# The first microseconds of a two-layer encoder step: zeros multiplied ahead of x, token squares moved to GpSimd, copies of x redistributed

## The chip, the core and the metric

The kernel runs on one core of one Trainium2 chip. The metric is device time in microseconds, the median of several runs. The engines are named as in the profile: PE is TensorE, PEld its weight load, ACT ScalarE, DVE VectorE, POOL GpSimd, SP SyncE.

## What is computed

A prompt of 256 tokens and a sample of 64 go through two layers of the same form; width 1024, inner width 2816. The weights are fp32.

```
def rmsnorm(x, g):
    y = xf * lax.rsqrt(jnp.mean(xf * xf, axis=-1, keepdims=True) + EPS)
    return y * g
def swiglu(x, w_gate, w_up, w_down):
    return (jax.nn.silu(x @ w_gate) * (x @ w_up)) @ w_down
for l in range(DEPTH):
    x = x + 0.5 * swiglu(rmsnorm(x, norm_ffn1[l]), w_ffn1_gate[l], w_ffn1_up[l], w_ffn1_down[l])
    m, st = token_mix(rmsnorm(x, norm_mix[l]), w_in[l], ...)   # DeltaNet, band attention, retention
    x = x + m
    x = x + 0.5 * swiglu(rmsnorm(x, norm_ffn2[l]), w_ffn2_gate[l], w_ffn2_up[l], w_ffn2_down[l])
y = rmsnorm(x, norm_final)
```

What matters here is the very first part: rmsnorm of x in layer 0, and the first gate and up products of the first swiglu.

## The kernel before

All 320 tokens stand side by side in the free dimension, and the model width is cut into eight blocks of 128 (k = 0 to 7, "eighths"). An fp32 product is made of three products of halves: each weight tile `raw` is split into a high part `whi` (ScalarE, a copy that rounds) and a low part `wlo` (VectorE, raw minus high part), and x times its norm gain likewise into `hh` and `hl`. For each block TensorE multiplies whi by hh, whi by hl and wlo by hh (L697 to L699 in `products`).

Weights come in units of 128 x 2048 by DMA from SyncE into three slots of `raw`; `whi` and `wlo` have two slots. Unit 0 is the first gate unit, unit 1 the first up unit, unit 2 the next gate unit. A slot of `raw` is loaded again once the unit's low part is made (`lo_done`). A unit's high part waits for the products of the unit two before it (`unit_used`). Every engine runs its own program in order, and semaphores tie them.

The opening: SyncE loads x token by token (`tok`) and units 0 to 2; ScalarE loads the identity and the parameter rows. When all of x has landed, TensorE transposes it, three transposes for each k, into PSUM bank k (L793). Then, for each k:

- ScalarE makes hh from the bank (L1243) and the eighth k of unit 0's high part (L1247). Ahead of k = 0, behind k = 2 and behind k = 5 it also squares and sums one tile of tokens (L1235, `token_squares`), and at the end takes Ln and Exp of the three sums (L1251, L1253).
- VectorE makes hl from the bank (L1617), copies the bank into `xT` (L1609, `copy_x`, counted by `x_in`) and makes the eighth k of unit 0's low part (L1603, `first_lo_part`).

TensorE starts unit 0's products when banks 0 and 1, into which they go, have been copied (`x_in` at 2), and then follows eighth by eighth (`first_ready`). Unit 1's high part (L1127) comes on ScalarE behind Exp, in one piece; its low part (L1516) on VectorE in one piece. Unit 1's products go into banks 2 and 3. Ahead of its eighth k = 3 TensorE does `token_statistics`: it transposes the parameter rows into banks 6 and 7 and spreads the tokens' factors, which GpSimd has put on diagonals (L555), over all partitions. ScalarE copies the result (`rstd`, L1196) and only then makes unit 2's high part; VectorE scales the gate by it (L1578) and then makes unit 2's low part.

`pT` is a buffer of 128 x 512 used much later by the attention; `tmp` is the working buffer for squares.

Of the kernel before, what the change touches and what calls it, by code (L numbers as in the profile page):

```python
# [31 lines left out]
P = 128  # L32
# [196 lines left out]
def build(nc, x_prompt, x_sample, state_gdn, state_conv, cache_k, cache_v, state_ret, norm_ffn1, w_g1, w_u1, w_d1,  # L229
# [4 lines left out]
    with ctx:  # L234
# [137 lines left out]
        token_rs = sem("token_rs")  # L372
        spread_rs = sem("spread_rs")
# [28 lines left out]
        x_in = sem("x_in")  # L402

# [129 lines left out]
        def _(pool):  # L533
# [17 lines left out]

            pool.wait_ge(ident_loaded, 16)
# [130 lines left out]
        def _(pe):  # L683
            def products(layer, u, i, nk, nb, hi, lo, banks, k0=0, start=True, stop=True, before=None, slot=None):

                if layer or u:
                    pe.wait_ge(lo_done, layer * UNITS + 4 * i + u + 1 + RAW)
                s, width = u % SPLIT, nb * P
                for k in range(nk):  # L690
                    if before:
                        before(k)
                    for b in range(nb):
                        out = psum[:, banks[b], 0:T]
                        at = k * width + b * P
                        wh, wl = whi[:, s, at:at + P], wlo[:, s, at:at + P]
                        pe.matmul(out, wh, hi[:, k0 + k, :], start=start and k == 0, stop=False)  # L697
                        pe.matmul(out, wh, lo[:, slot[k] if slot else k0 + k, :], start=False, stop=False)  # L698
                        mm = pe.matmul(out, wl, hi[:, k0 + k, :], start=False, stop=stop and k == nk - 1)  # L699
                mm.then_inc(unit_used, 1)  # L700
# [14 lines left out]
            def token_statistics():  # L715

                pe.wait_ge(par_loaded, PAR_LOADS * 16)
                pe.wait_ge(x_in, KD)
                for m in range(DEPTH):
                    mm = turn(psum[:, 6 + m, 0:NPAR], parrow[:, m, :])  # L720
                mm.then_inc(par_turned, 1)
                key = ("stat", 0)
                for t, (c0, _, L) in enumerate(TILES):
                    pe.wait_ge(spread_rs, t + 1)
                    mm = pe.matmul(small(key)[:, c0:c0 + L], C("ones", L), tmp[0:L, t, 0:L], start=True, stop=True)
                fill(mm, key)

# [7 lines left out]
            def ffn_products(layer, u0, f, ready, stat):  # L735
# [4 lines left out]
                def gate_up(n, i):  # L740
# [10 lines left out]
                    else:  # L751
                        pe.wait_ge(*S("product", NJ * f + 2 * i + n))
                    products(layer, u + 1, i, KD, 2, hh, hl, (2 - 2 * f, 3 - 2 * f),
                             before=(lambda k: token_statistics() if k == 3 else None) if opening else None)
# [40 lines left out]

            pe.wait_ge(ident_loaded, 16)
# [318 lines left out]
        def _(act):  # L1115
# [58 lines left out]
            def ffn(layer, u0, f, stat, norm, me):  # L1174
# [14 lines left out]
                for n in range(NJ):  # L1189
                    split_hi(layer, u0 + 2 * n + 1)  # L1190
# [41 lines left out]

            def token_squares(t, L):

                A(tmp[0:L, 4:8, 0:256], quarters_of(tok[0:L, t, :]), ACT.Square, accum_out=rs[0:L, t:t + 1]  # L1235
                  ).then_inc(token_rs, 1)
                act.wait_ge(token_rs, t + 2)

            token_squares(0, P)
            act.wait_ge(par_turned, 2)  # L1240
            for k in range(KD):
# [7 lines left out]
                if k in (2, 5):  # L1249
                    token_squares(k // 2, TILES[k // 2][2])  # L1250
# [254 lines left out]
        def _(dve):  # L1505
# [39 lines left out]
            def ffn(layer, u0, f, norm, me):  # L1545
# [19 lines left out]
                for n in range(NJ):  # L1565
# [3 lines left out]
                    split_lo(layer, u + 1)  # L1569
                    if n:  # L1570
                        act_lo_of(n - 1)
                    else:
                        if layer == 0 and f == 0:
                            dve.wait_ge(par_turned, 3)
                            me.do(V.tensor_copy(par_all[:, :, :], psum[:, 6:6 + DEPTH, 0:NPAR]))
                        dve.wait_ge(*S("rstd_done", 1 + 2 * f))
# [18 lines left out]

            me = Engine(dve, "dve_step")
# [9 lines left out]
            def copy_x(k):  # L1606
# [3 lines left out]
                dve.wait_ge(x_in, k + 1)  # L1610

            dve.wait_ge(par_turned, 1)
            V.tensor_copy(par_all[:, 0, 0:KD], psum[:, 7, 0:KD]).then_inc(par_turned, 1)
            dve.wait_ge(par_turned, 2)
            for k in range(KD):
# [3 lines left out]
                copy_x(k)  # L1619
# [329 lines left out]
```

## Time and profile before

| | |
|---|---|
| median of 3 runs | 1400.56 us (1400.49 to 1400.96) |
| span of the profiled execution | 1399.9 us |
| PE busy | 1373.7 us, 98% of the span |
| DVE, ACT, POOL busy | 58%, 48%, 9% |
| DMA | 191.02 MB, 136 GB/s |

The span is from the first to the last instruction of one execution; what lies around it is in the median and not in the span. Busy time of TensorE counts pipelined products with their ends, so that it is no measure of its speed. A timeline row gives start, duration, engine, line and operands, and in brackets the idle time ahead of it with the instruction that ended it.

### The profile page before, as it was taken

What the parts mean: (1) busy time and instruction counts of PE and PEld (TensorE: products, weight loads), DVE (VectorE), ACT (ScalarE), POOL (GpSimd) and SP (SyncE); (2) the same over time, 40 slices, a digit from 0 to 9 for tenths busy, and PEclk for the clock granted to TensorE, in tenths of its full rate; (3) what the DMA queues carried; (4) which work ended last, traced back from release to release, by engine and by line L of the source; (5) the groups of instructions that cost most, each with busy time, mean ns of one, the idle gap of its engine ahead of it and who ended that gap; (6) DMA issues with size and microseconds to landing.
All of it is one profiled execution on the core that took longest, in us unless ns stands there. A gap on an engine that the chain in (4) does not pass through costs nothing.

```text
span 1399.9 us, 27240 instructions
## 1 busy us (share of the span) xinstructions
PE 1373.7 (98%) x11479; PEld 1336.5 (95%) x11479; DVE 813.0 (58%) x990; ACT 673.5 (48%) x837; POOL 128.1 (9%) x186
## 2 busy tenths in 40 slices
PE   6999999999999999999999999999999999999997
PEld 5999999998998999999999999999989899999997
DVE  4655544588766555554455555456878665555432
ACT  5333433377677533333343333335767754333333
POOL 0200001040003200000120000012200031000010
PEclk9999999999999999999999999999999999999999
DMA  6744445532223444435565443554422334444452
GB/s 195 236 149 149 127 140 158 163 120 81 74 92 106 144 150 150 150 112 145 166 190 187 148 146 110 154 157 149 121 63 83 102 116 139 148 148 142 127 147 72
DMA packets 228306, 191.02 MB, mean 136 GB/s; under 512 B 4077, under 2 KB 225686, under 8 KB 228214
## 3 DMA queue, kind: packets, MB, share of 16 engines
q1 hardware_dynamic: 225360, 181.94, 42.7%
q0 software_dynamic: 2416, 7.55, 1.9%
q8 instruction: 64, 1.05, 0.3%
q10 hardware_dynamic: 438, 0.25, 0.1%
q14 instruction: 28, 0.23, 0.0%
HBM read 185.71 MB, written 5.59 MB: 137 GB/s over the span
## 4 chain that ended last, share of the span: by engine, by line
PE 95%; ACT 2%; DVE 2%; DMA 1%; issue 1%; SPq 0%; DVEq 0%; ACTq 0%
PE psum L697 22%; PE psum L698 22%; PE psum L699 22%; PE psum L842 6%; PE psum L844 5%; PE psum L843 5%; PE psum L788 2%; PE psum L793 1%; DVE wlo L1516 1%; ACT whi L1127 1%; PE psum L859 1%; DMA raw<-in_w_ffn_gate 1%; PE psum L861 1%; PE psum L860 1%; PE psum L888 1%; PE psum L940 1%
## 5 line engine op out<-in xcount | busy, mean ns | idle before, releaser
L1127 ACT ACTIVATE whi<-raw 128x2048 fp32r<-128x2048 f32 (+1 forms) x155 | 262.7, 1695 | 541.7 <-PE psum L699 525.8
L1516 DVE TENSOR_TENSOR wlo<-raw,whi 128x2048 fp32r<-128x2048 f32 (+1 forms) x155 | 313.1, 2020 | 225.7 <-ACT whi L1127 225.6
L697 PE MATMUL psum<-hh,whi 128*128 128x320 f32 x1408 | 436.5, 310 | 2.7 <-DVE wlo L1516 2.3
L698 PE MATMUL psum<-hl,whi 128*128 128x320 f32 x1408 | 435.5, 309 | 0.0
L699 PE MATMUL psum<-hh,wlo 128*128 128x320 f32 x1408 | 435.4, 309 | 0.0
L697 PEld LDWEIGHTS psum<-hh,whi 128*128 128x128 f32 x1408 | 264.7, 188 | 4.6 <-DVE wlo L1516 2.5
L698 PEld LDWEIGHTS psum<-hl,whi 128*128 128x128 f32 x1408 | 264.7, 188 | 0.1
L699 PEld LDWEIGHTS psum<-hh,wlo 128*128 128x128 f32 x1408 | 264.7, 188 | 0.0
L697 PE MATMUL psum<-act_hi,whi 128*128 128x320 f32 x704 | 217.9, 309 | 0.0
L698 PE MATMUL psum<-act_lo,whi 128*128 128x320 f32 x704 | 217.4, 309 | 0.0
L699 PE MATMUL psum<-act_hi,wlo 128*128 128x320 f32 x704 | 217.4, 309 | 0.0
L842 PE MATMUL psum<-hh,whi 128*128 128x320 f32 x496 | 162.6, 328 | 0.0
L844 PE MATMUL psum<-hh,wlo 128*128 128x320 f32 x496 | 153.2, 309 | 0.0
L843 PE MATMUL psum<-hl,whi 128*128 128x320 f32 x496 | 153.1, 309 | 0.0
L698 PEld LDWEIGHTS psum<-act_lo,whi 128*128 128x128 f32 x704 | 132.4, 188 | 0.0
L697 PEld LDWEIGHTS psum<-act_hi,whi 128*128 128x128 f32 x704 | 132.4, 188 | 0.0
L699 PEld LDWEIGHTS psum<-act_hi,wlo 128*128 128x128 f32 x704 | 132.4, 188 | 0.0
L842 PEld LDWEIGHTS psum<-hh,whi 128*128 128x128 f32 x496 | 93.2, 188 | 5.7 <-issue 2.7
L843 PEld LDWEIGHTS psum<-hl,whi 128*128 128x128 f32 x496 | 93.3, 188 | 1.5 <-issue 0.5
L844 PEld LDWEIGHTS psum<-hh,wlo 128*128 128x128 f32 x496 | 93.1, 188 | 0.0
L1529 DVE TENSOR_TENSOR wlo<-raw,whi 128x1024 fp32r<-128x1024 f32 x66 | 80.9, 1225 | 16.9 <-ACT whi L1136 15.1
L1136 ACT ACTIVATE whi<-raw 128x1024 fp32r<-128x1024 f32 x66 | 69.9, 1060 | 38.7 <-PE psum L844 37.1
(338 smaller groups left out, 1432.9 us busy)
## 6 DMA issues: line engine op xcount, KB each, us to landing
raw<-in_w_ffn_gate SPq DMA_DIRECT2D x44, 1024.0 KB, 5.4
raw<-in_w_ffn_up SPq DMA_DIRECT2D x44, 1024.0 KB, 5.4
raw<-in_w_ffn_down SPq DMA_DIRECT2D x64, 704.0 KB, 4.7
raw<-in_w_in SPq DMA_DIRECT2D x30, 1024.0 KB, 5.4
raw<-in_w_out SPq DMA_DIRECT2D x8, 1024.0 KB, 5.3
bias_copies<-bias_row POOLq DMA_DIRECT2D x2, 768.0 KB, 6.5
tok<-in_x_prompt SPq DMA_DIRECT2D x2, 512.0 KB
bias<-bias_copies POOLq DMA_DIRECT2D x2, 512.0 KB, 5.3
```

Source lines behind the costliest of these rows:

```text
L697: pe.matmul(out, wh, hi[:, k0 + k, :], start=start and k == 0, stop=False)
L698: pe.matmul(out, wh, lo[:, slot[k] if slot else k0 + k, :], start=False, stop=False)
L699: mm = pe.matmul(out, wl, hi[:, k0 + k, :], start=False, stop=stop and k == nk - 1)
L788: mm = pe.matmul(bank[0:L, h * width:(h + 1) * width], lhs(h), rhs(h), start=True, stop=True)
L793: return pe.transpose(out, src, C("ident", n, n))
L842: pe.matmul(out, wh, hh[:, k, :], start=k == 0, stop=False)
L843: pe.matmul(out, wh, hl[:, k, :], start=False, stop=False)
L844: mm = pe.matmul(out, wl, hh[:, k, :], start=False, stop=k == KD - 1)
L1127: ins = A(whi[:, u % SPLIT, 0:n], raw[:, u % RAW, 0:n], ACT.Copy)
L1136: ins = A(whi[:, u % SPLIT, cols], raw[:, u % RAW, cols], ACT.Copy)
L1516: V.tensor_tensor(wlo[:, s, 0:n], raw[:, u % RAW, 0:n], whi[:, s, 0:n].bitcast(F32), ALU.subtract).then_inc(lo_done, 1)
L1529: ins = V.tensor_tensor(wlo[:, s, cols], raw[:, u % RAW, cols], whi[:, s, cols].bitcast(F32), ALU.subtract)
```

## The change

- TensorE multiplies a zeroed `pT` ten times (128 x 128 by 128 x 256, fp32) into bank 0 before it waits for x. VectorE zeroes `pT` first.
- The squares of the first two token tiles leave ScalarE. GpSimd multiplies both by themselves in one instruction of 2048 columns, and sums them by nine in-place additions that halve the width, and a last one. It does so as soon as x has landed. ScalarE keeps the third tile's squares, now behind unit 1.
- VectorE copies x only for k = 0 and 1 in the loop. ScalarE copies k = 2 and 3 (behind its eighths 4 and 5). VectorE copies k = 4 to 7 behind unit 1's low part.
- Unit 1's high and low parts are made in two halves of 1024 columns, the high part ahead of the last squares, Ln and Exp. TensorE starts unit 1 on the first half.
- The token statistics stand ahead of unit 1's eighth k = 4 instead of k = 3, and wait for six copies counted on `x_in`.

The diff, without the declarations of three semaphores (`token_sq`, `x_in_act`, `zeros_made`):

```diff
--- before.py
+++ after.py
...
@@ -549,6 +552,16 @@
                     pool.wait_ge(*S(src, k + 1))
                     me.do(pool.tensor_tensor(tmp[:, 0, 0:T], tmp[:, 0, 0:T], tmp[:, k, 0:T], ALU.add), dst)
 
+            pool.wait_ge(x_loaded, 64)
+            wide = tmp.rearrange("p k c -> p (k c)")[:, 0:2 * D_MODEL].rearrange("p (t c) -> p t c", t=2)
+            pool.tensor_tensor(wide, tok[:, 0:2, :], tok[:, 0:2, :], ALU.mult).then_inc(token_sq, 1)
+            pool.wait_ge(token_sq, 1)
+            n, done = D_MODEL // 2, 1
+            while n > 1:
+                pool.tensor_tensor(wide[:, :, 0:n], wide[:, :, 0:n], wide[:, :, n:2 * n], ALU.add).then_inc(token_sq, 1)
+                n, done = n // 2, done + 1
+                pool.wait_ge(token_sq, done)
+            pool.tensor_tensor(rs[:, 0:2], wide[:, :, 0], wide[:, :, 1], ALU.add).then_inc(token_rs, 2)
             pool.wait_ge(ident_loaded, 16)
             pool.wait_ge(token_rs, 6)
             for t, (_, _, L) in enumerate(TILES):
@@ -684,7 +697,9 @@
             def products(layer, u, i, nk, nb, hi, lo, banks, k0=0, start=True, stop=True, before=None, slot=None):
 
 
-                if layer or u:
+                if layer == 0 and u == 1:
+                    pe.wait_ge(first_lo, KD)
+                elif layer or u:
                     pe.wait_ge(lo_done, layer * UNITS + 4 * i + u + 1 + RAW)
                 s, width = u % SPLIT, nb * P
                 for k in range(nk):
@@ -715,7 +730,7 @@
             def token_statistics():
 
                 pe.wait_ge(par_loaded, PAR_LOADS * 16)
-                pe.wait_ge(x_in, KD)
+                pe.wait_ge(x_in, KD - 2)
                 for m in range(DEPTH):
                     mm = turn(psum[:, 6 + m, 0:NPAR], parrow[:, m, :])
                 mm.then_inc(par_turned, 1)
@@ -724,6 +739,14 @@
                     pe.wait_ge(spread_rs, t + 1)
                     mm = pe.matmul(small(key)[:, c0:c0 + L], C("ones", L), tmp[0:L, t, 0:L], start=True, stop=True)
                 fill(mm, key)
+
+            def opening_step(k):
+
+                if k == 0:
+                    pe.wait_ge(x_in_act, 2)
+                elif k == 4:
+                    pe.wait_ge(lo_done, 2 + RAW)
+                    token_statistics()
 
             def statistics(i, summed, n):
 
@@ -751,7 +774,7 @@
                     else:
                         pe.wait_ge(*S("product", NJ * f + 2 * i + n))
                     products(layer, u + 1, i, KD, 2, hh, hl, (2 - 2 * f, 3 - 2 * f),
-                             before=(lambda k: token_statistics() if k == 3 else None) if opening else None)
+                             before=(lambda k: opening_step(k)) if opening else None)
 
                 def act_ready(k0):
                     return lambda k: pe.wait_ge(*S("act_lo_done", NJ * f + (k0 + k) // 2 + 1))
@@ -793,6 +816,9 @@
                 return pe.transpose(out, src, C("ident", n, n))
 
 
+            pe.wait_ge(zeros_made, 1)
+            for _ in range(10):
+                pe.matmul(psum[:, 0, 0:256], pT[:, 0:P], pT[:, 0:256], start=True, stop=True)
             pe.wait_ge(ident_loaded, 16)
             pe.wait_ge(x_loaded, 64)
             turn(psum[:, 7, 0:KD], parrow[R_F1:R_F1 + KD, 0, :]).then_inc(par_turned, 1)
@@ -1187,7 +1213,8 @@
                         squares(n, 1, marked(me, "sq_" + norm))
 
                 for n in range(NJ):
-                    split_hi(layer, u0 + 2 * n + 1)
+                    if layer or f or n:
+                        split_hi(layer, u0 + 2 * n + 1)
                     if n:
                         act_hi_of(n - 1)
                     elif layer == 0 and f == 0:
@@ -1229,14 +1256,6 @@
             act.wait_ge(unit_used, SPLIT)
             act.wait_ge(token_rs, 1)
             quarters_of = lambda x: x.rearrange("p (a b) -> p a b", a=4)
-
-            def token_squares(t, L):
-
-                A(tmp[0:L, 4:8, 0:256], quarters_of(tok[0:L, t, :]), ACT.Square, accum_out=rs[0:L, t:t + 1]
-                  ).then_inc(token_rs, 1)
-                act.wait_ge(token_rs, t + 2)
-
-            token_squares(0, P)
             act.wait_ge(par_turned, 2)
             for k in range(KD):
                 act.wait_ge(x_turned, k + 1)
@@ -1246,8 +1265,19 @@
                 done, count = (first_hi, k + 1) if k < KD - 1 else (hi_done, 1)
                 A(whi[:, 0, k * 256:k * 256 + 256], raw[:, 0, k * 256:k * 256 + 256], ACT.Copy).then_inc(done, 1)
                 act.wait_ge(done, count)
-                if k in (2, 5):
-                    token_squares(k // 2, TILES[k // 2][2])
+                if k in (4, 5):
+                    act.wait_ge(*marks_of(0)("hl_f1", k - 1))
+                    A(xT[:, k - 2, :], psum[:, k - 2, 0:T], ACT.Copy).then_inc(x_in_act, 1)
+                    act.wait_ge(x_in_act, k - 3)
+            act.wait_ge(landed[1], 16)
+            act.wait_ge(unit_used, 2)
+            for c, done, count in ((0, first_hi, KD), (1, hi_done, 2)):
+                cols = slice(c * SLOT // 2, (c + 1) * SLOT // 2)
+                A(whi[:, 1, cols], raw[:, 1, cols], ACT.Copy).then_inc(done, 1)
+                act.wait_ge(done, count)
+            act.wait_ge(token_rs, 3)
+            A(tmp[0:DEC, 4:8, 0:256], quarters_of(tok[0:DEC, 2, :]), ACT.Square, accum_out=rs[0:DEC, 2:3]).then_inc(token_rs, 1)
+            act.wait_ge(token_rs, 4)
             A(rs[:, :], rs[:, :], ACT.Ln, bias=C("eps"), scale=1.0 / D_MODEL).then_inc(token_rs, 1)
             act.wait_ge(token_rs, 5)
             A(rs[:, :], rs[:, :], ACT.Exp, scale=-0.5).then_inc(token_rs, 1)
@@ -1566,11 +1596,16 @@
                     u = u0 + 2 * n
                     if n:
                         product_of(n - 1)
-                    split_lo(layer, u + 1)
+                    if layer or f or n:
+                        split_lo(layer, u + 1)
                     if n:
                         act_lo_of(n - 1)
                     else:
                         if layer == 0 and f == 0:
+                            second_lo_part(0, first_hi, KD, first_lo, KD)
+                            second_lo_part(1, hi_done, 2, lo_done, 2 + RAW)
+                            for k in range(4, KD):
+                                copy_x(k, k - 1)
                             dve.wait_ge(par_turned, 3)
                             me.do(V.tensor_copy(par_all[:, :, :], psum[:, 6:6 + DEPTH, 0:NPAR]))
                         dve.wait_ge(*S("rstd_done", 1 + 2 * f))
@@ -1593,6 +1628,13 @@
                 update(KD - 1)
                 next_lo(KD - 1)
 
+            def second_lo_part(c, ready, n, done, count):
+
+                dve.wait_ge(ready, n)
+                cols = slice(c * SLOT // 2, (c + 1) * SLOT // 2)
+                V.tensor_tensor(wlo[:, 1, cols], raw[:, 1, cols], whi[:, 1, cols].bitcast(F32), ALU.subtract).then_inc(done, 1)
+                dve.wait_ge(done, count)
+
             me = Engine(dve, "dve_step")
             def first_lo_part(k):
 
@@ -1603,12 +1645,13 @@
                 V.tensor_tensor(wlo[:, 0, part], raw[:, 0, part], whi[:, 0, part].bitcast(F32), ALU.subtract).then_inc(done, 1)
                 dve.wait_ge(done, value)
 
-            def copy_x(k):
+            def copy_x(k, count):
 
                 dve.wait_ge(x_turned, k + 1)
                 V.tensor_copy(xT[:, k, :], psum[:, k, 0:T]).then_inc(x_in, 1)
-                dve.wait_ge(x_in, k + 1)
-
+                dve.wait_ge(x_in, count)
+
+            V.memset(pT[:, :], 0.0).then_inc(zeros_made, 1)
             dve.wait_ge(par_turned, 1)
             V.tensor_copy(par_all[:, 0, 0:KD], psum[:, 7, 0:KD]).then_inc(par_turned, 1)
             dve.wait_ge(par_turned, 2)
@@ -1616,7 +1659,8 @@
                 dve.wait_ge(*marks_of(0)("hh_f1", k + 1))
                 me.do(V.scalar_tensor_tensor(hl[:, k, :], psum[:, k, 0:T], column(0, G_ROW["f1"] + k),
                                              hh[:, k, :].bitcast(F32), ALU.mult, ALU.subtract), "hl_f1")
-                copy_x(k)
+                if k < 2:
+                    copy_x(k, k + 1)
                 first_lo_part(k)
 
             for layer in range(DEPTH):
```

## Rows read from the trace of the kernel before

**Rows 1.** The page's chain that ended last, shares by engine.

```profile
...
PE 95%; ACT 2%; DVE 2%; DMA 1%; issue 1%; SPq 0%; DVEq 0%; ACTq 0%
...
```

**Rows 2.** Timeline of TensorE, 8 to 36 us: start, duration, line, out<-in, [idle <-releaser].

```profile
...
8.91 7.38 PE L793 MATMUL psum<-cst,tok 128*128 128x128 f32 x24
...
16.92 0.47 PE L699 MATMUL psum<-hh,wlo 128*128 128x320 f32 x1
...
18.69 0.30 PE L697 MATMUL psum<-hh,whi 128*128 128x320 f32 x1
...
26.56 0.41 PE L697 MATMUL psum<-hh,whi 128*128 128x320 f32 x1 [1.45 <-DVE wlo L1516]
...
29.30 0.36 PE L793 MATMUL psum<-cst,parrow 117*128 117x117 f32 x2
...
35.61 0.41 PE L697 MATMUL psum<-hh,whi 128*128 128x320 f32 x1 [0.54 <-DVE wlo L1516]
...
```

**Rows 3.** Timeline of ScalarE, 8 to 22 us.

```profile
...
8.68 1.06 ACT L1235 ACTIVATE tmp<-tok 128x1024 f32<-128x1024 f32 x1 [3.11 <-DMA tok<-in_x_sample]
...
12.21 0.53 ACT L1243 ACTIVATE hh<-psum,par_all 128x320 fp32r<-128x320 f32 x1
...
13.21 0.53 ACT L1243 ACTIVATE hh<-psum,par_all 128x320 fp32r<-128x320 f32 x1
...
18.43 1.06 ACT L1235 ACTIVATE tmp<-tok 64x1024 f32<-64x1024 f32 x1
...
19.61 0.53 ACT L1243 ACTIVATE hh<-psum,par_all 128x320 fp32r<-128x320 f32 x1
...
21.64 0.30 ACT L1251 ACTIVATE rs<-rs,cst 128x3 f32<-128x3 f32 x1
...
```

**Rows 4.** Timeline of VectorE, 12 to 15 us.

```profile
...
12.83 0.55 DVE L1617 SCALAR_TENSOR_TENSOR hl<-psum,par_all,hh 128x320 fp32r<-128x320 f32 x1
...
13.42 0.49 DVE L1609 COPY xT<-psum 128x320 f32<-128x320 f32 x1
...
14.41 0.55 DVE L1617 SCALAR_TENSOR_TENSOR hl<-psum,par_all,hh 128x320 fp32r<-128x320 f32 x1
...
```

**Rows 5.** The chain that ended last in order of time: start us, us, what.

```profile
...
2.26 9.41 DMA raw<-in_w_ffn_gate
...
```

**Rows 6.** Groups by line and shape: count | busy us, mean ns | idle before.

```profile
...
L1136 ACT ACTIVATE whi<-raw 128x1024 fp32r<-128x1024 f32 x66 | 69.9, 1060 | 38.7 <-PE psum L844 37.1
...
L1529 DVE TENSOR_TENSOR wlo<-raw,whi 128x1024 fp32r<-128x1024 f32 x66 | 80.9, 1225 | 16.9 <-ACT whi L1136 15.1
...
L670 POOL TENSOR_TENSOR tmp<-tmp 128x640 f32<-128x640 f32 x6 | 8.6, 1435 | 31.8 <-ACT tmp L1154 31.8
...
```

**Rows 7.** Timeline of GpSimd, several windows.

```profile
...
22.38 1.83 POOL L555 TENSOR_SCALAR tmp<-cst,rs 128x128 f32<-128x128 f32 x3 [21.17 <-ACT rs L1253]
...
50.93 0.20 POOL L544 TENSOR_TENSOR spare<-cst 128x1 f32<-128x1 f32 x1 [10.05 <-DMA bias<-in_rel_bias]
...
198.78 1.21 POOL L550 TENSOR_TENSOR tmp<-tmp 128x320 f32<-128x320 f32 x1 [129.90 <-ACT tmp L1154]
...
256.02 0.75 POOL L550 TENSOR_TENSOR tmp<-tmp 128x320 f32<-128x320 f32 x1 [7.75 <-ACT tmp L1154]
...
```

**Rows 8.** Timeline of VectorE beside the additions at 198.78 and 256.02.

```profile
...
199.29 1.04 DVE L1542 SCALAR_TENSOR_TENSOR hl<-xT,par_all,hh 128x320 fp32r<-128x320 f32 x1
...
255.48 0.55 DVE L1542 SCALAR_TENSOR_TENSOR hl<-xT,par_all,hh 128x320 fp32r<-128x320 f32 x1 [0.76 <-ACT hh L1150]
...
```

**Rows 9.** Timeline of TensorE: a fp32 product, and the wait in layer 0.

```profile
...
257.72 0.70 PE L733 MATMUL psum<-tmp,cst 128*128 128x320 f32 x2
...
455.52 0.63 PE L710 MATMUL psum<-o_hi,whi_third 128*128 128x320 f32 x1 [2.50 <-DVE xT L1897]
...
458.88 0.32 PE L710 MATMUL psum<-o_hi,whi_third 128*128 128x320 f32 x1
...
```

**Rows 10.** Windows: us, busy (x) of PE, PEld, DVE, ACT, POOL, granted clock, DMA, GB/s.

```profile
...
456.00:457.00 1.00, 1.00 (x5) 1.00 (x5) 1.00 (x1) 0.94 (x3) 0.00 (x0) 0.50 0.97 315
...
```

More of the change, by code:

```diff
@@ L372, in build @@
         token_rs = sem("token_rs")
+        token_sq = sem("token_sq")
         spread_rs = sem("spread_rs")
@@ L402, in build @@
         x_in = sem("x_in")
+        x_in_act = sem("x_in_act")
+        zeros_made = sem("zeros_made")
         def small(key):
```

## The prediction

> **What bounds the kernel now.** I read the chain that ended last first: TensorE holds 95% of it [rows 1]. A change in the opening is therefore worth what it does to the start of the first stretch from which TensorE no longer waits. I found that in TensorE's own records in order of time [rows 2]. The reader is to see four things there. The 24 transposes of x take 7.38 us from 8.91. The products that follow are slow at first (0.47 us a record at 16.92, 0.30 at 18.69). TensorE waits 1.45 us for the second weight unit, whose products start at 26.56. It waits 0.54 us more for the third unit, which starts at 35.61. From there on the gaps that remain have nothing to do with the opening, so the whole change is the shift of that 35.61.
>
> What leads to 35.61 is a chain: token statistics on TensorE at 29.30, their copy on ScalarE, the third unit's high part there, its low part on VectorE. 35.61 - 29.30 = 6.31 us, and the change touches nothing in it but one eighth of a unit of TensorE's work, which is moved ahead of the statistics and does not lie on the chain. TensorE's wait before the third unit grows by that eighth, 0.91 us, to about 1.5 us. So I predict when the statistics start.
>
> Next I read ScalarE and VectorE over 12 to 24 us [rows 3, 4]. The first weights land at 2.26 + 9.41 = 11.67 [rows 5], so neither can be earlier than that, however early x is turned. Then ScalarE goes at 1.00 us an eighth (12.21 to 13.21) and VectorE at 1.58 (12.83 to 14.41): VectorE sets the pace of the first unit.
>
> **Part by part.**
> *Copies of x.* VectorE loses 0.49 us of copy and 0.04 of gap in six of its eighths: 1.58 - 0.53 = 1.05 us, about ScalarE's pace. Two copies go to ScalarE, at most 0.55 us each (its step from PSUM of the same size, 0.53 [rows 3]). ScalarE ends its eighth part at 12.21 + 7 x 1.00 + 2 x 0.55 = 20.3.
>
> *Token squares off ScalarE.* The squares cost 1.18 us each (18.43 to 19.61 [rows 3]). The first stood before the weights land, which hides it. The second goes to GpSimd. The third now comes behind the second unit.
>
> *Second unit in halves.* ScalarE takes 1.06 us a half, VectorE 1.23 [rows 6]. ScalarE: 21.4 and 22.5. VectorE, 0.1 behind each: 22.7 and 23.95. TensorE may start the second unit at 22.75, instead of 26.56. The first four eighths are 24 products; 18 took 26.56 to 29.30, so 0.152 each and 3.65 in all: 26.4. The four late copies of x end at 23.95 + 4 x 0.53 = 26.1, just ahead. ScalarE's third square starts at 22.5; Ln starts 1.18 later, the spreading on GpSimd 0.74 after that (21.64 to 22.38) and takes 1.83 us [rows 3, 7]: it ends at 26.2, and its last third is wanted some tenths after the statistics start. Three chains meet within 0.3 us; I add nothing for that, and up to 0.2. Undisturbed, the statistics start at 26.4 and not 29.30: **-2.9 us**.
>
> *GpSimd's squares.* A two-operand step costs 0.20 us with one column and 0.75 with 320 [rows 7], 1.72 ns a column; the 640-column group has 1.435 on average, 1.93 ns, part of it waiting [rows 6]. The product of 2048 columns: 3.7 to 4.15 us. The ten additions have 2046 columns together: 10 x 0.20 + 3.5 to 3.9. With 0.07 a gap the chain runs from x's landing, about 8.8 (ScalarE's first square starts at 8.68 on it), to 18.7 to 19.6 alone, and to some 21.7 with the waits below. ScalarE wants it at 22.5. The slack of at least 0.8 hides it; past that it costs one for one.
>
> *What GpSimd does to VectorE.* While a 320-column addition ran, a VectorE step with two operands in SBUF took 1.04 us, 0.55 without [rows 7, 8]; the addition took 1.21, not 0.75. They exclude each other. VectorE's low parts (raw minus high part) are such steps; its steps from PSUM are not. The long product ends at 12.5 to 13.0, the first low part wants to start at about 12.3, just ahead of the record at 12.83 [rows 4]. The 1024-column addition then holds it to about 14.6 to 15.1, while the second low part wants 13.95, behind the copy at 13.42: 0.6 to 1.1 late. The 512-column one costs the third 0.3 to 0.4 more; shorter ones fit beside VectorE's steps from PSUM. So VectorE is 0.9 to 1.5 late by the third eighth, plus 0.25 for its slower pace, and ScalarE's two copies of x give back 1.1. What is left is 0.05 to 0.65, and up to 0.1 for each of the short ones. Bounds: 0 (no meeting) and 1.9 (all at the high rate). I take **0.8**, the middle of the worked count with the short ones.
> The Trainium skill (GPSIMD Engine Reference, "Elementwise — side-by-side cycle accounting") speaks against this edit: a 2048-element fp32 addition there takes 4.5 us, about twice VectorE's. An estimate by that page makes the product 4.5 us, the loss 1.4 and the run 1399.1; no row here has that size, and I keep the rows' slope.
>
> *Zeros.* A product of this kind with 320 columns is two records, 0.70 us together with their tail [rows 9]; 256 columns are then 0.56 at the high clock level and up to 1.1 at the low one, and ten are 5.6 to 11 us from about 1.2 on. They end between 7 and 12, near x's landing. Weights land at 11.67, which hides even a delay of the first transposes of a microsecond. What the zeros buy is that the transposes end before about 14.0, when VectorE has freed the two banks, so that the first unit follows VectorE from there. It follows even if its first products are slow: VectorE's last eighth, behind ScalarE's at 20.3, sets its end near 22. I give the zeros no term beyond this.
>
> *The waits added* stand in front of nothing that could run: TensorE's at the first and fifth eighth of the second unit hold only that unit, ScalarE's on GpSimd holds its Ln and Exp. The loads of weights are queued as before, and their slots come free earlier.
>
> Sum: -2.9 + 0.8 = **-2.1 us**. The profiled execution has a span of 1399.9, the median is 1400.56, so 0.66 lies around the span and stays: 1400.56 - 2.1 = **1398.5 us**.
>
> **The rivals.**
> *The transposes stay slow.* For: transposes from 8.91 to 16.3 left the products after them at 0.47 us a record [rows 2], so the array may be back at the low level, or never have left it, when x lands. Then the first unit starts at 16.3 to 17.2, as before or later: nine slow products (the row at 18.69 is the tenth) in 2.4 us and 39 x 0.152 = 5.9, end 24.5 to 25.5, statistics at 28.2 to 29.1, -0.2 to -1.1: 1399.9. Against: the zeros are products like those with which the level rose by 18.69, and transposes of which the first part runs at the high level are enough.
> The Trainium skill (TensorE: Matmul & The Clock Gate, Part 4) says that transposes do not count as activity for the clock; by that rule the level can fall again during them, and the rows agree that they do not raise it.
>
> *The clock in the middle.* In each layer TensorE waits 2.50 us for x before the third output unit and then runs slow (two such places, one shown [rows 9]); the granted clock reads 0.50 there, the lower of its levels, 1.2 GHz [rows 10]. The twelve products from 455.52 to 458.88 take 3.36 us instead of 12 x 0.152 = 1.82: 1.5 us, twice in the run. The wait is short enough that a shift of everything by 2 us may spare one or both: -2.1 - 1.5 or - 3.0 gives 1397.0 or 1395.5. I take 1396 for it. Against: the three times lie within 0.5 us, so the fall seems steady. The new wait of 1.5 us before the third unit could bring a fall too (+1.5), but the 1.45 us before the second unit did not.
>
> *GpSimd becomes the chain: slower.* ScalarE's Ln waits for it. From an end after 22.3 each microsecond counts; from 25.2 on the gain of 2.9 is gone, from 28.0 on the run is slower by 2.8. Price: if columns of these two-row, in-place operands cost what a column of the spreading costs (1.83 us for 320 columns in three steps, less 3 x 0.20: 3.8 ns), 4094 columns are 15.6 us, with steps and gaps 18.5, end 27.3 and with waits 29.5: 1404.9. Against: every two-operand row is at half that price.
>
> *It does nothing:* VectorE and GpSimd lose to each other all that the copies save: the 1.9 bound and 1.0 more, 1400.6.
>
> **How the numbers follow.** Forecast 0.55 (its own range 1397.6 to 1399.6), transposes slow or nothing gained 0.15, clock spared 0.24, GpSimd as the chain 0.06. 0.2% (2.8 us) is about what a measurement of this kernel can tell from no change. Faster by more: the clock case and a little of the forecast where nothing meets, 0.31. Within: 0.62. Slower: 0.07. The range reaches from within the clock case to the no-gain case: 1395.6 to 1400.5.
>
> **What would show it.** VectorE's eighths at about 1.05 us, its second and third low parts stretched to 0.7 to 1.1 us beside GpSimd; GpSimd's last addition before 22; TensorE's second unit starting at 22.7 to 23.8, statistics at 26.4 to 27.6, the third unit 6.3 after. The prediction is wrong if GpSimd ends after 22.5, if the first unit's products start at 16 or later, if low parts are not stretched (then -2.9), or if the records after the 2.5 us waits are 0.31 us.

## The result

The changed kernel takes 1403.29 us against 1400.40 for the kernel before (medians of 15 runs each): ratio 1.0017, 95% interval 1.0010 to 1.0024 (the quotient of the two medians, 1.0021, lies in it). It is slower by 2.9 us, where a gain of 2.1 was forecast and the range ended at 1400.5. Twelve of the fifteen lie at 1402.7 to 1404.6 and three at 1399.8 to 1401.4; the profiled execution (1403.86, span 1402.1 against 1399.9) is one of the twelve.

The opening first. TensorE's timeline of the changed kernel answers [rows 2]:

```profile
1.45 7.18 PE L821 MATMUL psum<-pT 128*128 128x256 f32 x20 [1.45 <-DVE pT L1654]
...
8.71 4.64 PE L816 MATMUL psum<-cst,tok 128*128 128x128 f32 x24
15.50 0.63 PE L712 MATMUL psum<-hh,whi 128*128 128x320 f32 x1 [2.15 <-DVE xT L1651]
15.93 0.47 PE L713 MATMUL psum<-hl,whi 128*128 128x320 f32 x1
...
28.37 0.36 PE L816 MATMUL psum<-cst,parrow 117*128 117x117 f32 x2
...
34.69 0.41 PE L712 MATMUL psum<-hh,whi 128*128 128x320 f32 x1 [1.40 <-DVE wlo L1546]
```

The zeros do their work on the transposes, 4.64 us in place of 7.38. Then TensorE waits 2.15 us for VectorE, its first products are slow again, and the third unit starts at 34.69 in place of 35.61. The opening gains 0.92 us, not 2.1.

Less than half of the 0.92 is the change's. The first weights landed earlier in this execution, and ScalarE's first step on them stands 0.55 us earlier; in the kernel before and in the changed one it is:

```profile
11.76 0.42 ACT L1247 ACTIVATE whi<-raw 128x256 fp32r<-128x256 f32 x1 [1.21 <-DMA raw<-in_w_ffn_gate]
11.21 0.42 ACT L1266 ACTIVATE whi<-raw 128x256 fp32r<-128x256 f32 x1 [1.21 <-DMA raw<-in_w_ffn_gate]
```

Counted from that step the third unit starts at 23.85 us before and at 23.48 after, a gain of 0.37. That the landing is no work of the change shows in four of the experiments below that leave the opening as it was and only put zero products ahead of it: the step lies between 11.05 and 12.42 there, and the third unit 23.86 to 23.88 behind it.

VectorE, which answers [rows 4], shows what TensorE waited for:

```profile
10.71 0.49 DVE L1651 COPY xT<-psum 128x320 f32<-128x320 f32 x1
11.73 2.61 DVE L1645 TENSOR_TENSOR wlo<-raw,whi 128x256 fp32r<-128x256 f32 x1 [0.52 <-ACT whi L1266]
14.37 0.55 DVE L1660 SCALAR_TENSOR_TENSOR hl<-psum,par_all,hh 128x320 fp32r<-128x320 f32 x1
14.96 0.49 DVE L1651 COPY xT<-psum 128x320 f32<-128x320 f32 x1
...
15.94 0.55 DVE L1660 SCALAR_TENSOR_TENSOR hl<-psum,par_all,hh 128x320 fp32r<-128x320 f32 x1
16.53 0.43 DVE L1645 TENSOR_TENSOR wlo<-raw,whi 128x256 fp32r<-128x256 f32 x1
16.99 0.55 DVE L1660 SCALAR_TENSOR_TENSOR hl<-psum,par_all,hh 128x320 fp32r<-128x320 f32 x1
```

The first low part takes 2.61 us, the later ones 0.43. GpSimd's timeline has the cause, and that its own chain ends early:

```profile
8.02 3.60 POOL L557 TENSOR_TENSOR tmp<-tok 128x2048 f32<-128x2048 f32 x1 [6.80 <-DMA tok<-in_x_sample]
11.70 7.42 POOL L561 TENSOR_TENSOR tmp<-tmp 128x1024 f32<-128x1024 f32 x9
19.25 0.19 POOL L564 TENSOR_TENSOR rs<-tmp 128x2 f32<-128x2 f32 x1
24.64 1.84 POOL L568 TENSOR_SCALAR tmp<-cst,rs 128x128 f32<-128x128 f32 x3 [5.20 <-ACT rs L1283]
```

The 1024-column addition, the first of the nine, starts at 11.70, 0.03 us ahead of that low part, and takes 2.36 us. The granted clock (windows: us, busy of PE, PEld, DVE, ACT, POOL, clock, DMA, GB/s) is at its lower level, 1.2 GHz, after the wait:

```profile
14.00:20.00 6.00, 4.50 (x17) 4.50 (x18) 5.62 (x12) 4.78 (x11) 4.68 (x10) 0.50 0.42 134
21.00:33.00 12.00, 12.00 (x84) 11.81 (x82) 7.42 (x12) 6.60 (x10) 1.66 (x3) 1.00 0.55 176
1031.00:1034.00 3.00, 3.00 (x13) 2.94 (x12) 1.94 (x6) 0.00 (x0) 0.00 (x0) 0.50 0.48 164
```

The last of these rows is a thousand microseconds later, and there the time goes. I set each product's start in one trace beside the same product's in the other. The changed kernel is 0.92 us ahead at 34.69, 1.44 at 469 (it gains 0.5 between 250 and 340 us, where short waits of the kernel before are missing, one of them 0.22 us at 335.69) and still 1.44 in layer 1 at 1027; at 1030.87 it is 1.31 behind, at 1034 2.75, at 1100 1.99, at the end 2.21. TensorE's timeline of the changed kernel at that place:

```profile
1027.83 0.20 PE L988 MATMUL psum<-Vn,Ysb 32*32 32x32 f32 x3
1027.87 0.45 PE L992 MATMUL psum<-Ysb,Vn 32*32 32x32 f32 x29
1030.87 0.26 PE L992 MATMUL psum<-Ysb,Vn 32*32 32x32 f32 x2 [2.56 <-issue]
1031.06 0.63 PE L868 MATMUL psum<-hh,whi 128*128 128x320 f32 x1
1031.49 0.47 PE L869 MATMUL psum<-hl,whi 128*128 128x320 f32 x1
...
1034.16 0.31 PE L870 MATMUL psum<-hh,wlo 128*128 128x320 f32 x1
```

In the middle of a loop over 32 small products TensorE stands still for 2.56 us and waits for nothing that the trace shows ("issue"). The clock is low behind it, which costs 1.4 us more (0.27 us a product in place of 0.147). The kernel before has a gap of this kind too, but another one:

```profile
1035.89 0.34 PE L962 MATMUL psum<-Vn,Ysb 32*32 32x32 f32 x10
1036.97 0.28 PE L962 MATMUL psum<-Vn,Ysb 32*32 32x32 f32 x5 [0.74 <-issue]
```

No edit touches these lines. So there were two questions: what moved this gap, and what ate the gain in the opening.

### The profile page after: what moved, and what is told of

It is laid out like the page before. It is cut to its first block, busy times and chain, and to the rows that moved or that the text cites. A ratio compares the mean times of both kernels' runs of the same rounds, so it can differ in the third digit from the quotient of the medians.

```text
span 1402.1 us, 27295 instructions
## 1 busy us (share of the span) xinstructions
PE 1380.1 (98%) x11499; PEld 1343.5 (96%) x11499; DVE 814.9 (58%) x990; ACT 672.2 (48%) x836; POOL 141.9 (10%) x197
## 3 DMA queue, kind: packets, MB, share of 16 engines
q8 instruction: 64, 1.05, 0.3%
## 4 chain that ended last, share of the span: by engine, by line
PE 95%; DVE 2%; ACT 1%; DMA 1%; issue 0%; SPq 0%; DVEq 0%; ACTq 0%
PE psum L712 22%; PE psum L713 22%; PE psum L714 22%; PE psum L868 6%; PE psum L870 5%; PE psum L869 5%; PE psum L811 2%; PE psum L816 1%; DVE wlo L1546 1%; PE psum L885 1%; ACT whi L1153 1%; PE psum L887 1%; PE psum L886 1%; PE psum L914 1%; DMA raw<-in_w_ffn_gate 1%; PE psum L966 1%
```

## Experiments on the gap in layer 1

The kernel before was timed again beside each group of runs, at 1400.97 to 1401.02 us; the ratios below go by that.

**The zeros alone**, on the kernel before:

```diff
+            pe.wait_ge(zeros_made, 1)
+            for _ in range(10):
+                pe.matmul(psum[:, 0, 0:256], pT[:, 0:P], pT[:, 0:256], start=True, stop=True)
...
+            V.memset(pT[:, :], 0.0).then_inc(zeros_made, 1)
```

> The kernel before with the ten zero products alone: VectorE clears a tile, TensorE multiplies it ten times ahead of the transposes of x; nothing else of the change. Theory A (the twenty records that the zeros add move the places in TensorE's stream where more instructions have to be fetched, and one such place now falls into the dense 32x32 products of layer 1): about 2 to 4 us over the kernel before in most runs, 1402 to 1404, with one gap of 2 us or more without a releaser near 1028 to 1037, and the granted clock at 0.50 behind it. Rival B (the loss comes with the earlier weights, copies and GpSimd's work, by their times, not by the zeros): 1399.5 to 1400.6, no such gap. Rival C (the zeros' own activity costs clock later): 1402 to 1404 too; the run with tiny products tells A from C.

1405.67 us, ratio 1.0035 (1.0021 to 1.0050), 1.7 above A's range; a gap of 2.57 us at 1028.88, the clock at 0.50 behind it. B falls.

**The change without the zeros** (the same lines taken out of it):

> The changed kernel without the ten zero products and the tile cleared for them; GpSimd's squares, the copies on ScalarE and the second unit in halves stay. Theory A: TensorE's stream is within three or four instructions of the kernel before, so the gap of 2.56 us near 1028 is back to under 1 us and the clock doesn't fall behind it; the opening gains 0 to 1.2 us, so 1399.2 to 1400.6. Rival B: the gap stays, 1402 to 1404. For the opening: if the zeros are what brings the third unit 0.92 us forward, it starts at 35.2 to 35.7 here; if copies and halves do, at 34.7 or earlier.

1399.32, ratio 0.9986 (0.9977 to 0.9996), the longest gap in layer 1 0.20 us. As A has it. The third unit starts at 34.43, no later than with the zeros (23.40 us behind ScalarE's first step on the weights, with the zeros 23.48): as changed, they bring the opening nothing.

**Half the records, the same columns**: `range(5)` and `0:512` in place of `range(10)` and `0:256`.

> The changed kernel with five zero products of 512 columns in place of ten of 256: the same columns, the same time on TensorE, but ten records fewer in its stream. Theory A: the places of the fetches move by ten records against the changed kernel, so the gap near 1028 changes its length or its place and the total with it: anything from 1399 to 1404, not the changed kernel's 1403.3 by necessity. Rivals B and C: the opening and the activity are the same, so 1403.3 within 0.5.

1400.65, ratio 0.9997 (0.9987 to 1.0007), 2.6 below the changed kernel with the same zero columns; the gap in layer 1 is 0.67 us at 1030.17. B and C, which had 1403.3, miss it. The opening differs too, which I had not expected: the third unit starts at 34.00, 22.67 us behind the first step on the weights, as the slow products end at 19.0 and not at 20.4. Why isn't shown.

**The records without the work**: the zeros alone, one column each (`0:1`).

> The kernel before with ten zero products of one column each ahead of the transposes: as many records as the change adds, next to no time and no columns. Theory A: the same loss as with the real zeros, 1402 to 1404, with the long gap near 1028 to 1037 and the clock at 0.50 behind it. Rivals B and C: as the kernel before, 1400.4 within 0.5.

1404.78, ratio 1.0028 (1.0018 to 1.0038), 0.8 above A's range. The trace of this kernel has the gap at the end of the same loop:

```profile
1027.99 0.45 PE L970 MATMUL psum<-Ysb,Vn 32*32 32x32 f32 x30
1030.47 0.21 PE L970 MATMUL psum<-Ysb,Vn 32*32 32x32 f32 x1 [2.03 <-issue]
1030.61 0.49 PE L846 MATMUL psum<-hh,whi 128*128 128x320 f32 x1
```

Forty records that compute next to nothing cost 3.8 us, a thousand microseconds after they ran. C falls with B. Now I count all of TensorE's records in the trace (weight loads, products, waits) from the start. The last one ahead of the longest gap of each layer is:

```text
records put ahead      layer 0: position (longest gap, us)   layer 1: position (longest gap, us)
  0  before               7152 (0.63)                           17232 (0.74)
  0  without zeros        7152 (0.91)                           17232 (0.20)
 20  five zeros           7152 (0.71)                           16976 (0.67)
 40  the change           7152 (0.67)                           16976 (2.56)
 40  zeros alone          7152 (0.39)                           16976 (2.57)
 40  records alone        7152 (0.32)                           16976 (2.03)
```

Within a layer the gap stays at its position in the stream, or moves by 17232 - 16976 = 256, whatever product stands there. (From one layer to the other the distance is no multiple of 256; a trace that lacks some records would do that, which isn't shown.) The lengths do not follow the position: 0.74 and 0.20 us stand at the same one. That led to the next two: **64 and 20 products** of 32x32 by one column in the kernel before, 256 and 80 records.

> The kernel before with 64 zero products of 32x32 by one column ahead of the transposes, 256 records in TensorE's stream (four a product), where ten products had 40. In the kernels so far every gap of layer 0 without a releaser stands at record 7152 of the stream and every one of layer 1 at 16976 or 17232, 256 apart. Theory A (instructions come in pieces of 256 records of 64 B; what counts is where the piece borders fall in the program, so a shift by a whole piece is no shift): as the kernel before, 1400.4 within 0.8, the gaps at 7408 and 17488, at the same products as before. Rival B (each record more ahead costs, or the stream's length does): at least as slow as with ten products, 1404 or more.

> The kernel before with 20 such zero products of 32x32 by one column, 80 records. Theory A: with this shift no piece of 256 records near 1015 to 1035 lies wholly within one dense stretch of 32x32 products (the fastest would take 3.4 us, against 1.8 with 40 records), so there is no long gap in layer 1: 1399.2 to 1400.8, twice the shift and none of the loss. Rival B: at least as slow as with 40 records, 1403.5 or more.

256 records: 1402.17, ratio 1.0010 (1.0000 to 1.0020), above A's 1401.2 and well below B's 1404. The gap of layer 0 is at 7408, as A says, and layer 1 has none over 0.15 us. In the profiled execution the third unit starts 0.67 us later than in the kernel before, but so does ScalarE's first step on the weights (12.42 in place of 11.76): that is the landing and not the products, and why the median is 1.2 above isn't explained. 80 records: 1402.46, ratio 1.0006 (0.9997 to 1.0016), a miss between the two, though the interval holds no change as well: the gaps are at piece borders again (5616, 16720, 16976, 18512), but there is one of 0.58 us where I expected none. So positions follow the rule, and lengths don't follow mine, which was that a piece has to lie wholly in a dense stretch.

**The change, realigned.** The sharpest test is to add records to the changed kernel until its shift is a whole piece, 40 + 216 = 256, at a place where TensorE has time:

```diff
                     token_statistics()
+                    for q in range(54):
+                        r = slice(q % 4 * 32, q % 4 * 32 + 32)
+                        pe.matmul(psum[r, 5, 511:512], pT[r, 0:32], pT[r, 0:1], start=True, stop=True)
```

> The changed kernel as it is, with 54 zero products of 32x32 by one column behind the token statistics on TensorE: 216 records, which with the 40 of the ten zeros make 256, one piece. They cost TensorE 1.5 to 3 us at a place where it waits 1.40 us before the third unit, so the opening loses 0 to 1.6. Theory A (the changed kernel loses 3 us in layer 1 only because the borders of the pieces have moved against the program): the gap of 2.56 us near 1028 is gone, any that is left is under 1 us, the clock isn't at 0.50 there, and the time is 1399.5 to 1401.5, 2 to 4 below the changed kernel with 216 records more. Rival B: 1403.3 or more, and the gap is there.

1399.28, ratio 0.9986 (0.9977 to 0.9995), 0.2 below A's range: 4.0 us below the changed kernel, with 216 records more. Its timeline, at the product that had the 2.56 us and at the place of the kernel before, and its clock:

```profile
1027.81 0.46 PE L995 MATMUL psum<-Ysb,Vn 32*32 32x32 f32 x31
1028.20 0.41 PE L871 MATMUL psum<-hh,whi 128*128 128x320 f32 x1
...
1034.41 0.31 PE L991 MATMUL psum<-Vn,Ysb 32*32 32x32 f32 x9
1034.91 0.28 PE L991 MATMUL psum<-Vn,Ysb 32*32 32x32 f32 x6 [0.19 <-issue]
```

```profile
1031.00:1034.00 3.00, 3.00 (x74) 2.67 (x74) 1.44 (x5) 2.27 (x6) 0.00 (x0) 1.00 0.53 178
```

The gap is back at the kernel before's product, 0.19 us long, and the clock stays up; the third unit starts at 34.78, so the opening is as it was. Theory A stands for where a gap falls and for the sign of the change; how long a gap gets it doesn't tell.

## Experiments on the opening

**GpSimd taken out of VectorE's way.** Five zeros of 512 columns, and the squares of tiles 0 and 1 on ScalarE, before the weights land:

```diff
-            pool.tensor_tensor(wide, tok[:, 0:2, :], tok[:, 0:2, :], ALU.mult).then_inc(token_sq, 1)
... (and the additions)
+            token_squares(0, P)
+            token_squares(1, P)
             act.wait_ge(par_turned, 2)
```

> The changed kernel with five zero products of 512 columns, and with the token squares of tiles 0 and 1 on ScalarE, both ahead of its first step on x, in place of GpSimd's. Theory D (GpSimd's 1024-column addition held VectorE's first low part for 2.2 us, in that wait the clock fell, and that is what ate the opening's gain): the first low part takes 0.42 us, TensorE's first product starts at 13.4 to 14.0 at the high clock level, the statistics at 26.2 to 26.8 and the third unit at 32.4 to 33.1, against 34.00 with GpSimd's squares; 1399.0 to 1400.0. Rival E (the first unit is bound by TensorE's clock after the transposes anyway): the third unit within 0.3 of 34.0 and the time within 0.4 of 1400.65.

1398.20, ratio 0.9982 (0.9973 to 0.9992), 2.8 below the kernel before and 0.8 better than D's range. TensorE and then VectorE in its trace:

```profile
7.96 4.64 PE L805 MATMUL psum<-cst,tok 128*128 128x128 f32 x24
13.48 0.41 PE L701 MATMUL psum<-hh,whi 128*128 128x320 f32 x1 [0.88 <-DVE xT L1647]
...
31.89 0.41 PE L701 MATMUL psum<-hh,whi 128*128 128x320 f32 x1 [1.42 <-DVE wlo L1542]
```

```profile
11.89 0.42 DVE L1641 TENSOR_TENSOR wlo<-raw,whi 128x256 fp32r<-128x256 f32 x1
```

D stands and E falls: the low part is 0.42, the first unit starts at 13.48 at 0.147 us a product, and the third unit at 31.89 is 2.1 ahead of the same kernel with GpSimd's squares (34.00), and 0.5 ahead of D's range. From ScalarE's first step on the weights it is 20.83 us, 3.0 less than in the kernel before.

**Only the order changed**: in the kernel with five zeros and GpSimd's squares, the additions wait for the first low part.

```diff
             pool.wait_ge(token_sq, 1)
+            pool.wait_ge(first_lo, 1)
```

> The changed kernel with five zero products of 512 columns, and with one wait more on GpSimd: its additions start only when VectorE's first low part is done. This is the order that the prediction assumed. Theory D: the first low part takes 0.42 us, TensorE's first product starts at 13.4 to 13.9 at the high clock level, and the 1024-column addition now holds the second low part, 1.0 to 2.0 us in place of 0.42; the third unit at 32.4 to 33.2, between 31.89 without GpSimd's squares and 34.00 with the additions ahead; 1398.3 to 1399.6. Rival E (the additions cost VectorE the same wherever they fall): the third unit at 34.0 within 0.3, 1400.65 within 0.5.

1399.99, ratio 0.9990 (0.9981 to 0.9999); above the time expected by 0.4, the starts inside. VectorE and TensorE:

```profile
11.83 0.43 DVE L1646 TENSOR_TENSOR wlo<-raw,whi 128x256 fp32r<-128x256 f32 x1 [1.27 <-ACT whi L1267]
...
13.50 1.56 DVE L1646 TENSOR_TENSOR wlo<-raw,whi 128x256 fp32r<-128x256 f32 x1
...
15.68 0.80 DVE L1646 TENSOR_TENSOR wlo<-raw,whi 128x256 fp32r<-128x256 f32 x1
```

```profile
13.53 0.42 PE L713 MATMUL psum<-hh,whi 128*128 128x320 f32 x1 [0.81 <-DVE xT L1652]
...
15.21 0.61 PE L713 MATMUL psum<-hh,whi 128*128 128x320 f32 x1 [0.54 <-DVE wlo L1646]
15.61 0.47 PE L714 MATMUL psum<-hl,whi 128*128 128x320 f32 x1
...
32.96 0.41 PE L713 MATMUL psum<-hh,whi 128*128 128x320 f32 x1 [1.42 <-DVE wlo L1547]
```

The stretch moves to the second and third low parts, 1.14 and 0.38 us long, just what the prediction had worked out for this order. The clock falls here too, later (at 15.15 us, behind waits of 0.81 and 0.54 us; in the kernel with ScalarE's squares one wait of 0.88 us and then dense products left it up). The third unit starts 21.65 us behind the first step on the weights: 2.2 less than in the kernel before, where the prediction had 2.1, and 0.82 more than without GpSimd's squares, where it had 0.8. VectorE's first half of the second unit ends at 22.97 here and TensorE's second unit starts at 23.02, so VectorE's lateness sets it, and the slow products end just in time. For the order that it assumed, the prediction's sum for the opening comes out.

**ScalarE's squares and no zeros:**

> The changed kernel without zeros and with the token squares of tiles 0 and 1 on ScalarE ahead of its first step on x. Theory F (the zeros are worth 2 us or more once VectorE isn't held, because transposes and first products then run at the high clock level; with VectorE held they were worth 0.4): the third unit at 33.6 to 34.6, against 31.89 with zeros; no gap over 1 us without a releaser; 1398.9 to 1400.0. Rival G (with VectorE free the zeros are worth nothing, the shorter eighths alone do it): the third unit at 31.9 to 32.4, 1397.0 to 1398.2.

1399.11, ratio 0.9984 (0.9975 to 0.9993).

```profile
7.96 7.38 PE L805 MATMUL psum<-cst,tok 128*128 128x128 f32 x24
15.27 0.63 PE L701 MATMUL psum<-hh,whi 128*128 128x320 f32 x1
15.70 0.47 PE L702 MATMUL psum<-hl,whi 128*128 128x320 f32 x1
...
34.30 0.41 PE L701 MATMUL psum<-hh,whi 128*128 128x320 f32 x1 [1.42 <-DVE wlo L1539]
```

F stands. The third unit's start in four kernels: no zeros 34.43 with GpSimd's squares and 34.30 with ScalarE's; five zeros 34.00 and 31.89. Each of the two alone is worth 0.1 to 0.4 us, together 2.5. Counted from ScalarE's first step on the weights, as the landing differs from one execution to the next, it is 23.40, 23.26, 22.67 and 20.83: 0.1 and 0.7 alone, 2.6 together. Without zeros TensorE's slow products set the pace and a free VectorE helps nobody; with VectorE held, the clock falls in the wait and takes back most of what the zeros gave.

**Two more stream shifts on the version that wins.** Twenty zeros of 128 columns (80 records), and five zeros with 59 small products behind the token statistics (20 + 236 = 256 records):

> As the run before it, with twenty zero products of 128 columns in place of five of 512: the same columns, 80 records of the stream in place of 20. Theory A: no piece of 256 records near 1015 to 1035 is taken in one dense stretch, so no gap over 0.5 us in layer 1; with the opening of theory D 1397.8 to 1399.2, below both kernels. Rival B: 60 records more cost, 1401 or more.

> The changed kernel with five zero products of 512 columns, the token squares of tiles 0 and 1 on ScalarE, and 59 zero products of 32x32 by one column behind the token statistics (20 + 236 = 256 records). Theory A: gaps without a releaser only where the kernel before has them, 0.6 to 0.9 us each, and not the 1.22 us near 1027; with 0 to 1.6 us lost in the opening 1397.3 to 1399.5. Rival B: the gap near 1027 stays at 1.2 us or grows, 1398.2 to 1400.

80 records: 1399.01, ratio 0.9984 (0.9974 to 0.9993), with a gap of 0.86 us at 16976 where I had expected none over 0.5. 256 records: **1397.84**, ratio 0.9978 (0.9969 to 0.9987), 3.2 below the kernel before, the best here; the third unit is at 31.89, the gap near 1027 is gone and one of 0.80 in layer 0 is left. Against the run with 20 records, 1398.20, the intervals overlap.

## Why the prediction was wrong, step by step

- **The squares fit on GpSimd: right.** Product 3.60 us (3.7 to 4.15 worked out from the rows), end 19.4 (18.7 to 19.6 alone, some 21.7 with waits, from a start 0.8 later), the spreading at 26.5, ahead of the statistics. The Trainium skill (GPSIMD Engine Reference, "Elementwise — side-by-side cycle accounting") has 4.5 us for 2048 columns of a fp32 addition; here the two-operand product took 3.60.
- **VectorE at 1.05 us an eighth: right** (15.94 to 16.99). ScalarE's two copies (0.44 each) and the halves took as long as worked out too.
- **"I take 0.8" for GpSimd's hold on VectorE: failed.** The prediction let the first low part go ahead of the 1024-column addition by some tenths of a microsecond, with the product ending at 12.5 to 13.0. It ended at 11.62, as it started at 8.02 in place of about 8.8 and was shorter, and the addition was ahead by 0.03 us. In the three experiments that let GpSimd start freely it was ahead too, by 0.10 to 0.27 us. With the order that I had assumed, the second and third low parts are 1.5 us late in sum, at the upper end of the 0.9 to 1.5 of the count. With the other it is 2.2 at once, over the bound of 1.9, and it falls before the first unit. A race between two engines whose order hangs on tenths of a microsecond wanted two cases, each with its price.
- **"Even if its first products are slow": failed.** The zeros had no term, since VectorE was to set the first unit's end near 22. VectorE was done at 22.2, but TensorE's products were slow from 15.50 to 20.4, and the unit's last ones ran until 24.85. The prediction priced slow products and a late start each by itself (its rival "transposes stay slow"), not a wait for VectorE between fast transposes and the first unit, which brought the clock down again. The rival's gain of 0.2 to 1.1 holds (0.92, or 0.37 without the earlier landing), but by another road: the transposes were fast and the first unit started at 15.5, ahead of its 16.3 to 17.2.
- **The new wait of 1.5 us before the third unit: right**, 1.40 and no fall of the clock.
- **"The clock in the middle": not here.** The falls after the two waits for x stayed. In the kernel with 20 zeros and ScalarE's squares the first of them is missing, and its lead grows from 4.2 to 5.6 us across that wait: the mechanism exists.
- **"From there on the gaps that remain have nothing to do with the opening": failed, and it decided the sign.** That sentence made the whole change equal to the shift at the third unit, -0.92 as measured. The trace of before did show a gap with the releaser "issue" in layer 0 and one in layer 1, 0.6 to 0.7 us; I passed over them as TensorE's own. They belong to the stream, which the change makes longer by 40 records near its start. The lead of 1.44 loses 2.75 at the gap (2.56 of it the gap), 1.44 to the clock, and gets back 0.8 where the kernel before has its own gap: 1.95 behind. A wait in layer 1 that is 0.45 in place of 0.17 makes it 2.2, the profiled execution's difference. The failed step is thus the path: the sum had no term for TensorE's own gaps past the third unit, and no rival and no sign of being wrong looks at them.

That the zeros and the opening are innocent of the loss is shown by the kernel with records alone and by the realigned one. What is open: why the gap is 2.0 to 2.6 us with 40 records, 0.7 to 1.2 with 20, 0.6 to 0.9 with 80 and from nothing to 0.74 with none or a whole piece, and why three executions of the changed kernel in fifteen don't pay.

## What to carry to other kernels

Every instruction put ahead of a long unrolled stream shifts all that comes after it, so compare the "issue" gaps of the busiest engine far behind the edit before crediting or blaming the edit. If they moved, pad to a whole piece (here 256 records) and time again: it took 4.0 us off the changed kernel, while a whole piece ahead of the kernel before came out at a ratio of 1.0010 (1.0000 to 1.0020). Compare starts in an opening from the landing of the first loads, not from the start of the trace. When two engines race for the same memory port, fix the order with a wait, or move the work to an engine that doesn't compete. Work that keeps the clock up was worth little here where a long wait followed it (0.7 us of the third unit's start at most), and 2.4 where only a wait of 0.88 us did.

## What the runs showed of the hardware

- **Instruction pieces.** Gaps without a releaser stood, in each layer, at positions a multiple of 256 apart over all kernels, 0.15 to 2.57 us long, in or just behind stretches of 32x32 products, where a piece of 256 records is used up in as little as 1.8 us. In the changed kernel the instruction queue's packets are recorded at 1017.35, 1021.61 and 1028.62, the last 0.3 us after TensorE has stopped; in the kernel before at 1019.15, 1024.76 and 1029.66, and it doesn't stop there. The queue's 64 packets of 256 records are 16384, TensorE's loads and products alone 22998, so this queue's packets aren't every refill; that a late packet is the cause is likely and not shown, and what keeps one back wasn't tried. The Trainium skill (Runtime: NRT & Kernel Launch, "Instruction fetch mechanics") says that instructions are refilled in blocks of 256 and calls the cost of crossing a border mostly hidden; the traces agree on the 256, and here a border cost 2.56 us and the clock.
- **Order at the port.** 2.61 us for a 256-column step of VectorE when GpSimd's 1024-column addition was 0.03 ahead, 0.42 alone, 1.56 for the next one when the first was ahead. The Trainium skill (SBUF — State Buffer, "Who interferes with whom") says that a VectorE step with two inputs in SBUF and a GpSimd step that reads SBUF exclude each other and that issue order decides who waits; the traces agree.
- **The clock's reading in the opening.** In the kernel with ScalarE's squares and no zeros the window below reads 1.00, while its products follow each other at 0.27 us, the pace that goes with 0.50 elsewhere. The trace's first record of the clock is a rise at 19.86 us there, so the column has nothing to go by before it. In the opening the distance of products tells more than this column.

```profile
14.00:19.00 5.00, 5.00 (x19) 4.38 (x19) 4.65 (x10) 4.68 (x11) 0.00 (x0) 1.00 0.48 151
```
